# Order of the first transposes in an eight-core encoder layer: by column halves instead of by tiles

### Which function is being tuned?

```python
def rms_norm(x, g):
    xf = x.astype(jnp.float32)
    y = xf * lax.rsqrt(jnp.mean(xf * xf, axis=-1, keepdims=True) + RMS_EPS)
    return (y * g.astype(jnp.float32)).astype(x.dtype)

def swiglu(x, w1, w2):
    z = x @ w1
    return (jax.nn.silu(z[..., :FFN_HIDDEN]) * z[..., FFN_HIDDEN:]) @ w2

h = h + MACARON * rms_norm(swiglu(rms_norm(h, ffn1_norm_pre[i]), ffn1_w1[i], ffn1_w2[i]), ffn1_norm_post[i])
```

### Which lines change?

The turns go through A11 of the first four tiles, then A12, A21 and A22, in place of A11 and A12 alternating by tile. ScalarE's and VectorE's queues follow, with the norms closer together and the splits of the first weight items (`item_hi_act`, `item_lo_dve`) at other places. On TensorE seven turns, not eight, stand before the first product, and the last four stand behind the last first product. The load of tile 3 goes ahead of that of weight quarter 2.

```diff
--- before.py
+++ after.py
@@ -136,8 +136,7 @@
          ("A22", "B22"))
 FIRST_ITEMS = ("B11", "B12", "B21", "B22")
 FIRST_SLOT = 3
-TURNS = [(x, b) for b in range(4) for x in ("A11", "A12")] + [(x, b) for b in range(4) for x in ("A21", "A22")] + \
-    [(x, b) for x in ("S1", "S3", "S2", "S4") for b in range(4)]
+TURNS = [(x, b) for x in ("A11", "A12", "A21", "A22", "S1", "S3", "S2", "S4") for b in range(4)]
 
 
 def item_of(u, right):
@@ -686,23 +685,21 @@
             warm(ACT.Sqrt)
             norm(0)
             norm(1)
-            keep(0, 2)
+            item_hi_act(act, 3)
             norm(2)
-            keep(2, 4)
+            keep(0, 1)
             norm(3)
-            keep(4, 6)
-            item_hi_act(act, 3)
-            keep(6, 8)
+            keep(1, 3)
+            item_hi_act(act, 4)
+            keep(3, 7)
             norm(4)
-            item_hi_act(act, 4)
+            keep(7, 8)
+            item_hi_act(act, 5)
             norm(5)
+            item_hi_act(act, 6)
             norm(6)
             norm(7)
-            keep(8, 12)
-            item_hi_act(act, 5)
-            keep(12, 16)
-            item_hi_act(act, 6)
-            keep(16, 20)
+            keep(8, 20)
             act.wait_ge(ident_ready, 1)
             nc.scalar.activation(ident_r[:, :], ident[:, :], ACT.Copy).then_inc(identr_ready, 1)
             keep(20, 24)
@@ -738,23 +735,20 @@
             dve.wait_ge(rows_turned, 1)
             norm(0)
             norm(1)
-            rest(0, 2)
+            item_lo_dve(dve, 3)
             norm(2)
-            rest(2, 4)
+            rest(0, 1)
             norm(3)
-            rest(4, 6)
-            item_lo_dve(dve, 3)
-            rest(6, 8)
+            rest(1, 4)
+            item_lo_dve(dve, 4)
+            rest(4, 8)
+            item_lo_dve(dve, 5)
             norm(4)
-            item_lo_dve(dve, 4)
             norm(5)
+            item_lo_dve(dve, 6)
             norm(6)
             norm(7)
-            rest(8, 12)
-            item_lo_dve(dve, 5)
-            rest(12, 16)
-            item_lo_dve(dve, 6)
-            rest(16, 18)
+            rest(8, 18)
             s2(0)
             rest(18, 20)
             s2(1)
@@ -857,11 +851,12 @@
         def ffn1_pe(pe):
             pe.wait_ge(ident_ready, 1)
             gain_pe(pe)
-            start_turns(pe, 0, 8)
-            for n, upto in enumerate((12, 16, 18, 22, 26, 30, 32)):
+            start_turns(pe, 0, 7)
+            for n, upto in enumerate((8, 8, 10, 15, 19, 23, 28)):
                 first_pe(pe, n)
-                start_turns(pe, (8, 12, 16, 18, 22, 26, 30)[n], upto)
+                start_turns(pe, (7, 8, 8, 10, 15, 19, 23)[n], upto)
             first_pe(pe, 7)
+            start_turns(pe, 28, 32)
 
             def down_step(step):
                 n, k = divmod(step, GROUPS)
@@ -2705,8 +2700,8 @@
             load_x(1)
             load_quarter(sp, 0, 0)
             load_x(2)
+            load_x(3)
             load_quarter(sp, 2, 0)
-            load_x(3)
             load_quarter(sp, 3, 0)
             load_x(4)
             load_quarter(sp, 1, 0)
```

### What did one profiled run look like?

The page is one execution under the profiler, slowest core; times in us unless marked ns, Lnnn a source line. Parts: engine busy times, 40 slices in busy tenths (PEclk is TensorE's granted clock), DMA queues, the critical chain, the costliest instruction groups (busy, mean ns, idle before and its releaser), DMA issues.

```text
span 1032.4 us, 13639 instructions; the slowest of 8 cores (1029.8 to 1032.4 us)
## 1 busy us (share of the span) xinstructions
PE 1008.0 (98%) x4835; PEld 831.6 (81%) x4835; DVE 779.0 (75%) x1069; ACT 547.0 (53%) x849; POOL 177.9 (17%) x159
## 2 busy tenths in 40 slices
PE   6999999999999999999999999999999999999997
PEld 4888888888888888888888888896877889778885
DVE  6877766766766766766778879796967836989997
ACT  7553343333333343345444466576575745788886
POOL 2603203202212212220000000117342022000000
PEclk8999999999999999999999999999999999999999
DMA  7133333333423433379978874896246996999992
GB/s 224 24 92 112 104 90 113 113 82 113 120 79 108 130 86 92 122 226 273 286 221 243 229 208 124 254 268 186 73 140 185 291 288 187 320 300 320 330 311 101
DMA packets 128053, 185.05 MB, mean 179 GB/s; under 512 B 8843, under 2 KB 65217, under 8 KB 127986
## 3 DMA queue, kind: packets, MB, share of 16 engines
q1 hardware_dynamic: 119522, 153.98, 52.2%
q0 software_dynamic: 8464, 30.20, 8.7%
HBM read 159.24 MB, written 24.90 MB: 178 GB/s over the span
## 4 chain that ended last, share of the span: by engine, by line
PE 87%; DVE 7%; ACT 3%; DMA 2%; issue 1%; SPq 0%; DVEq 0%; ACTq 0%
PE acc L489 27%; PE acc L491 27%; PE acc L490 27%; DVE w_lo L475 3%; DMA w_raw<-w_in 2%; ACT w_hi L471 1%; PE acc L811 1%; DVE x_in L721 1%; PE acc L1840 1%; PE acc L2387 1%; PE acc L1442 1%; PE acc L1949 0%; PE acc L1397 0%; DMA x_in<-x 0%; DVE A_lo L729 0%
## 5 line engine op out<-in xcount | busy, mean ns | idle before, releaser
L475 DVE TENSOR_TENSOR w_lo<-w_raw,w_hi 128x1024 fp32r<-128x1024 f32 x141 | 169.2, 1233 | 32.1 <-ACT w_hi L471 30.4
L471 ACT ACTIVATE w_hi<-w_raw 128x1024 fp32r<-128x1024 f32 x150 | 156.4, 1057 | 60.6 <-PE acc L491 55.5
L489 PE MATMUL acc<-S_hi,item_hi 128*128 128x512 f32 x336 | 130.7, 389 | 0.0
L490 PE MATMUL acc<-S_lo,item_hi 128*128 128x512 f32 x336 | 130.7, 389 | 0.0
L491 PE MATMUL acc<-S_hi,item_lo 128*128 128x512 f32 x336 | 130.7, 389 | 0.0
L489 PE MATMUL acc<-item_hi 128*128 128x512 f32 x308 | 120.3, 391 | 0.0
L491 PE MATMUL acc<-item_hi,item_lo 128*128 128x512 f32 x308 | 119.9, 389 | 0.0
L490 PE MATMUL acc<-item_lo,item_hi 128*128 128x512 f32 x308 | 119.8, 389 | 0.0
L931 DVE TENSOR_TENSOR item_lo<-item_f,item_hi 128x512 fp32r<-128x512 f32 x85 | 74.5, 877 | 58.7 <-ACT item_hi L916 58.7
L489 PE MATMUL acc<-A_hi,item_hi 128*128 128x512 f32 x284 | 111.9, 394 | 0.7 <-DVE A_lo L729 0.7
L491 PE MATMUL acc<-A_hi,item_lo 128*128 128x512 f32 x284 | 111.1, 391 | 0.0
(11 more groups left out here) (375 smaller groups left out, 2053.4 us busy)
## 6 DMA issues: line engine op xcount, KB each, us to landing
w_raw<-ffn_w SPq DMA_DIRECT2D x66, 512.0 KB, 8.9
w_raw<-w_in SPq DMA_DIRECT2D x46, 512.0 KB, 6.7
quarter<-ffn_w SPq DMA_DIRECT2D x88, 256.0 KB, 4.9
down_raw<-ffn_w SPq DMA_DIRECT2D x88, 256.0 KB, 5.5
down_raw<-hid_dram SPq DMA_DIRECT2D x77, 256.0 KB, 4.8
hid_dram<-hid_sum POOLq DMA_DIRECT2D x11, 1024.0 KB, 6.0
hid_dram<-hid_f POOLq DMA_DIRECT2D x11, 512.0 KB, 3.2
x_in<-x SPq DMA_DIRECT2D x8, 512.0 KB, 10.0
```

Source lines behind the costliest of these rows:

```text
L471: nc.scalar.activation(w_hi[:, b % SPLIT, :], w_raw[raw_slot(b)][:, :], ACT.Copy).then_inc(whi_ready, 1)
L475: nc.vector.tensor_tensor(w_lo[:, b % SPLIT, :], w_raw[raw_slot(b)][:, :], w_hi[:, b % SPLIT, :].bitcast(F32), ALU.subtract).then_inc(wlo_ ...
L489: nc.tensor.matmul(acc, a_hi, b_hi, start=first, stop=False, skip_group_check=more)
L490: nc.tensor.matmul(acc, a_hi, b_lo, start=False, stop=False, skip_group_check=more)
```

### How long did it take before?

| what | value |
| --- | --- |
| median of 3 runs | 1036.41 us (1035.41 to 1036.88) |
| the profiled execution's own time | 1034.42 us |
| its span, slowest core | 1032.4 us (cores: 1029.8 to 1032.4) |
| TensorE busy | 1008.0 us (98%) |
| VectorE busy | 779.0 us (75%) |
| ScalarE busy | 547.0 us (53%) |
| share of TensorE in the chain that ended last | 87% |
| granted TensorE clock, 15 to 20 us / 20 to 25 us | 0.54 / 0.78 |

### What was predicted before the run?

TensorE, busy 98% of the span without a real gap from 19.34 us, was taken as the bound, so the first product's start counted. Terms: -1.8 + 0.4 - 0.4 + 1.3 = -0.5 us, giving 1036.0 us, range 1034.3 to 1037.7.

### Did it help?

The kernel now needs 0.55% more time.

| what | before | changed |
| --- | --- | --- |
| median of 6 runs | 1036.76 us | 1042.86 us |
| ratio of the times | | 1.0055, 95% interval 1.0044 to 1.0066 |
| profiled execution: its own time, span | 1034.42, 1032.4 us | 1042.60, 1040.5 us |
| spans of the cores | 1029.8 to 1032.4 us | 1036.0 to 1040.5 us |
| first product starts, median of the cores | 19.3 us | 19.3 us |

The medians hold a few runs in which one die's clock was low, which the ratio leaves out, and the first four experiments fell on a chip whose clock was low for long stretches in every kernel (the kernel before took 1123.62 us there), so of those four only the first 65 us are read.

The account below looks back on a forecast made before the run.

Parts of the forecast that it names:

- The start: First product on TensorE: needs only lower halves of tiles 0 to 3, would start near 17.5 us, gain about 1.8 us.
- The fourth norm: Ahead of the first product: its end would come near 14.7 us, where its product ended at 16.66 before.
- the transposes of three upper halves ahead of the product: TensorE's queue before the first product: they would hold it from near 17.0 to about 17.5 us.
- The later norms and splits come just in time: Queues behind the first product: no new wait from norms and splits, with 0.5 to 1 us to spare.
- The end wait: Behind the last first product: last four turns' rounding and remainder no longer hidden, 0.60 + 0.69 with handover, about 1.3 us.
- The first products at half clock are the same few either way: TensorE's clock in the first products: same number slow before and after, so no term in the sum.
- The counted risk: VectorE, four norms before the A21 remainders, feeds middle products late, end wait on top: 1037.5 us; slower by over 0.2%: 0.12.
- The forecast's two terms of 0.4 us: Behind the start on TensorE: one more turn costs 0.44 us, less about 0.4 us of small waits that vanish.

Follow-up runs that it names:

- the first four experiments: Changed kernel with, in turn: last four turns ahead of last first product; turns sooner; last remainders ahead of sum and splits; last transposes five times. Only first 65 us read.

### Why was the prediction wrong?

The prediction was 1036.0 us, no change; the change made the kernel 0.55% slower (1.0044 to 1.0066), about 5.7 us. **The main cause is the order of TensorE's queue: it hands the transposed halves out late, VectorE starves early and is late at the end, and TensorE stands 3.7 us ahead of the next unit on every core and then runs that unit's first product at reduced clock, 4.2 to 4.4 us instead of 2.7.** With other counts of transposes between the products (eight groups of four transposes ahead of the first product in place of seven, every later one sooner, none behind the last product), and all else of the change left in, the kernel was back at 1.0006 of the time before (0.9996 to 1.0016). Which of these three shifts does how much is open, but for the last: alone it left the kernel 3.6 us slower. "The next unit" is below the first one of seven products, which needs all 32 remainders.

- **The start (forecast 1.8 us sooner): nothing came.** The first product started at 19.3 us before and after (medians of the cores). Two steps were off. The fourth norm ended at 15.51, not 14.7 us: ScalarE idled 1.22 us for the load of tile 2, which the forecast had taken from no row. And the transposes of three upper halves ahead of the product were meant to cost 0.5 us; with the fourth tile's lower half they ran in one row at half clock, 3.68 us for sixteen transposes, so the product waited for TensorE itself until 18.89 us on the slowest core, while the remainder it needs was ready at 18.04. The forecast's own row said so: at 1.97 us for eight, sixteen transposes from 14.7 us on end at about 18.6, not at 17.5, and that leaves 0.7 us of the 1.8.
- **"The later norms and splits come just in time" held for TensorE and hid the fault.** TensorE had no gap over 0.2 us until the last transposes, which started at 51.97 us. But VectorE stood 3.24 us for the eighth transposed half, which the change puts behind the first product, with four norms queued behind it; then 2.46 us for one behind the fifth product. Its idle time up to the last remainder rose from 5.2 to 9.0 us on the slowest cores. The Trainium skill, "TensorE: Matmul & The Clock Gate", section "Architectural detail", says that ScalarE and VectorE take their instructions strictly in order; this trace agrees, as none of the four norms passed the waiting remainder in those 3.24 us.
- **The end wait (forecast 1.3 us, found 3.7): the step that failed.** It was priced as one rounding and one remainder (0.60 + 0.69) behind the last transpose, as if VectorE had nothing else to do. The four remainders stand in a row there (2.48 us) and behind the earlier remainders, a sum and three splits of weight items, a chain that runs from 47.9 to 57.5 us. With the four remainders put ahead of the sum and two of the splits the wait was 1.99 us. With the last four groups of transposes put ahead of the last product the next unit still began at 57.7 us (57.6 in the changed kernel). 0.8 us of the chain is one split that took 1.48 us in place of 0.68; the kernel before had such a long split too (1.51 us), but not where TensorE waited for it.
- **The clock was not in the sum.** "The first products at half clock are the same few either way" looked only at the start. Behind the 3.7 us wait the granted clock was 0.62 from 57.5 to 62 us on the slowest core, and the product took 1.6 us more (median of the cores). Most matmuls there ran 0.63 us, those at full clock 0.39; these are the 1.2 and 2.4 GHz levels. The Trainium skill, same page, section "What's actually happening", says the clock is gated by default and TensorE's own activity releases it; the trace agrees, the product that lost it being the one behind the idle stretch.
- **The counted risk had the right engine, at the wrong place and size.** The strongest way to slower named VectorE feeding late and gave 1037.5 us, with 12% for slower; it blamed the four norms in a row and looked for holes in the middle products, where there were none, and not for the debt at the end. With other counts on TensorE the four norms in a row stayed and the time came back.

The sum that the profiles give up to the second product of the next unit, by medians of the cores: the first product's start 0; the start of the next unit 3.4 us later (57.6 against 54.2), which is the wait of 3.7 us less 0.3, as the transposes ahead of it ended at 53.9; clock 1.6; together 5.0 us. The forecast's two terms of 0.4 us for one more group of transposes behind the start and for small waits gone were thus about right in sum. With the last four groups of transposes ahead of the last product the second product came 3.6 us late, and the whole time was 3.6 us over before. The 0.7 us between 5.0 and 5.7 lie within the interval (from 4.6 us). A wait near the end of the program may hold them: in the changed kernel's profile TensorE stood there 0.55 to 2.28 us for a remainder, behind a late load of weights, where it stood 0.61 to 0.63 before and 0.61 to 0.67 in the two kernels with moved transposes that were timed whole. Why the load was late is open.

### What carries over to other kernels?

When one queue's order is changed, step through the queue of every engine that it feeds up to the next point where all must meet, and write down each engine's idle time: an engine that starves while the critical one runs without a gap can build a debt, paid at the next wait for everything (here 8.3 us of idleness in place of 5.3, and a wait of 3.7 us). Price a tail behind such a point by what stands in the feeding engine's queue at that moment, not by the length of its last two instructions. If TensorE then idles for some microseconds, add the slow clock of the matmuls behind it, here 1.6 us on 3.7.

### What did the runs show of the hardware?

- How often TensorE's clock was lost behind an idle stretch: 3.7 us idle, all 8 cores; 1.9 to 2.0 us, 4 of 8 cores in the kernel with the last remainders first and 3 of 8 in the one with the last transposes repeated. In the kernel with the last four groups of transposes ahead of the last product, 1.4 us of idleness was followed by half clock on 4 of the 8 cores in one profile (3.1 to 3.2 us for these transposes, 2.42 on the others) and on 2 of 8 in another. Which core lost it changed from kernel to kernel.
- The clock record can miss a slow stretch: it reads 1.00 for 15 to 20 us of the changed kernel, where sixteen transposes took 3.68 us; sixteen take 1.91 us later.
- An item split on VectorE took 1.48 us where its like takes 0.68 (48.53 us in the changed kernel), with GpSimd's subtractions running from 44.78 to 49.47; it was so on all 8 cores (1.48 to 1.50). The Trainium skill, "SBUF — State Buffer", section "Who interferes with whom", says that a VectorE instruction with two inputs from SBUF contends with a GpSimd instruction that reads SBUF, and the one issued second waits; the trace fits, the split ending 0.5 us after GpSimd's did. In the kernel with the transposes sooner the same split took 0.68 to 0.69 us beside GpSimd's work, whose three operations then took 5.27 us in place of 4.69.
